# Attention's eviction order, and a place in the third projection bank for the convolution's ninth transposed block

## The edit

In attention ScalarE now evicts the first two groups of a block before the exponentials of the next block, and the third after them; the output columns of block 0 are evicted before the exponentials of block 2, and the next head's queries are rounded within block 8, not at the end of block 7. VectorE takes the remainders in the matching order: two groups, then the inverse and the normalisation of the next block, then the third. In the convolution the ninth transposed block goes to the 128 columns that a projection leaves free in its third bank (`last_block`), so TensorE's wait for the copy out of bank 6 goes; a wait ahead of a projection's third tile guards that place.

```diff
@@ attention, ScalarE
-                        evacuate(h, j, 0)
+                        ng = len(groups(j))
+                        for n in range(min(2, ng)):
+                            evacuate(h, j, n)
                         if j % 2 == 0 and j + 1 < NB:
                             exps(h, j + 1)
-                        for n in range(1, len(groups(j))):
+                        if more and j == NB - 1:
+                            rounded_queries(h + 1)
+                        for n in range(2, ng):
                             evacuate(h, j, n)
+                        if j == 0:
+                            out_cols(h, j)
                         if j % 2 == 0 and j + 2 < NB:
                             exps(h, j + 2)
                         if more and j == 4:
                             rounded_weights(h + 1)
-                        if more and j == NB - 2:
-                            rounded_queries(h + 1)
-                        if j % 2 == 0:
+                        if j and j % 2 == 0:
                             out_cols(h, j)
@@ attention, VectorE
-                        rest_of_group(h, j, 0)
+                        ng = len(groups(j))
+                        for n in range(min(2, ng)):
+                            rest_of_group(h, j, n)
                         if j % 2 == 0 and j + 1 < NB:
                             inverse(h, j + 1)
-                        if j:
-                            rest_of_group(h, j, 1)
-                        if j % 2 == 0 and j + 1 < NB:
                             normalise(h, j + 1)
-                        if j:
-                            rest_of_group(h, j, 2)
+                        if more and j == NB - 1:
+                            rest_of_queries(h + 1)
+                        for n in range(2, ng):
+                            rest_of_group(h, j, n)
...
-                        if more and j == NB - 2:
-                            rest_of_queries(h + 1)
@@ convolution
+        def last_block(v):
+            return PS[:, 3 * (v % 2) + 2, TILE:TILE + P]
...
                     for t in range(NT):
+                        if t == NT - 1 and not first and turned:
+                            pe.wait_ge(td_ok, 8 * i + 2 * v - 2)
...
                     for b in range(NB):
-                        if b == 8:
-                            pe.wait_ge(td_ok, 8 * i + 2 * v + 1)
-                        last = pe.transpose(PS[:, 6 + b // 4 % 2, P * (b % 4):P * (b % 4) + P], act_[:, v % 2, cols(b)], g.ident[:])
+                        out = PS[:, 6 + b // 4, P * (b % 4):P * (b % 4) + P] if b < 8 else last_block(v)
+                        last = pe.transpose(out, act_[:, v % 2, cols(b)], g.ident[:])
...
-                        project(i, v)
+                        project(i, v, turned=kind != "c" or v == 1)
...
-                    dve.tensor_copy(tok[:, v % 2, 8], PS[:, 6, 0:P]).then_inc(td_ok, 1)
+                    dve.tensor_copy(tok[:, v % 2, 8], last_block(v)).then_inc(td_ok, 1)
```

More of the change, by code:

```diff
@@ L2155, in _, with project @@
             def _(pe):
-                def project(i, v, first=False):
+                def project(i, v, first=False, turned=True):
                     pe.wait_ge(lo_ok, 4 * i + v + 1)
```

## The program it belongs to

```python
# attention, 8 heads; 128 context tokens read context keys, 1024 latent tokens read 1152 keys
s = (q_nope @ k_nope.T + q_rope @ k_rope.T) * ATTN_SCALE
p = softmax(s, axis=-1)
o = p @ v
# Mamba-2 mixer: projection to 3072 channels, depthwise convolution over 3 tokens, SiLU
zxbcdt = h @ w_in
xbc = silu(centred_depthwise_conv(zxbcdt[..., D_INNER:D_INNER + CONV_DIM], conv_w, conv_b))
x, b_in, c_in = split(xbc)
```

## Baseline

| what | value |
|---|---|
| time, median of 3 runs | 3984.31 us (3980.92 to 3984.36) |
| profiled execution | 3981.62 us, span 3980.0 us |
| mean granted TensorE clock | 0.944 |
| TensorE busy | 3555.7 us, 89% |
| VectorE busy | 1411.6 us, 35% |
| ScalarE busy | 1207.1 us, 30% |
| attention's transposes, first to last | 231.7 to 756.8 us |
| convolution's transposes, first to last | 2100.5 to 2372.8 us |

### Its profile

How to read it: one execution, slowest core, us unless ns; L and a number is a source line. 1 busy time by engine, 2 the same in 40 slices (tenths; PEclk the granted TensorE clock), 3 DMA queues, 4 the chain that set the end, 5 groups by cost and what they waited for, 6 DMA issues and landing times. The chain is left out here.

```text
span 3980.0 us, 59985 instructions
## 1 busy us (share of the span) xinstructions
PE 3555.7 (89%) x23251; PEld 3038.9 (76%) x23251; DVE 1411.6 (35%) x2313; ACT 1207.1 (30%) x1968; POOL 1196.5 (30%) x771
## 2 busy tenths in 40 slices
PE   5989999786899999997999997798897499999996
PEld 3588888774898999987989994466454499999995
DVE  2246566525211111114004447887442611111112
ACT  2134444412222222314212220365222223322232
POOL 0100000100444545542110015797000045555442
PEclk8999999996899999998999998899998599999998
DMA  7110000036888888863222247854532478778885
GB/s 300 46 37 9 11 9 7 32 108 248 296 292 292 295 293 295 293 236 125 77 71 73 78 127 289 307 195 161 192 148 105 172 263 290 277 277 290 294 290 195
DMA packets 336637, 735.82 MB, mean 185 GB/s; under 512 B 24733, under 2 KB 82546, under 8 KB 317746
## 3 DMA queue, kind: packets, MB, share of 16 engines
q1 hardware_dynamic: 300160, 630.60, 43.6%
q0 software_dynamic: 25504, 73.15, 6.3%
q10 hardware_dynamic: 10898, 31.07, 2.0%
HBM read 635.78 MB, written 98.99 MB: 185 GB/s over the span
## 5 line engine op out<-in xcount | busy, mean ns | idle before, releaser
L1660 POOL TENSOR_TENSOR moe_wd_lo<-moe_wd,moe_wd_hi 128x2048 fp32r<-128x2048 f32 x128 | 575.4, 4527 | 21.9 <-ACT moe_wd_hi L1761 21.2
L1719 PE MATMUL banks<-moe_xT,mix_wg 128*128 128x144 f32 x4096 | 521.9, 287 | 3.4 <-ACT moe_xT L1755 3.4
L1719 PEld LDWEIGHTS banks<-moe_xT,mix_wg 128*128 128x128 f32 x4096 | 514.4, 191 | 6.9 <-issue 4.2
L1719 PE MATMUL banks<-moe_xT,mix_wu 128*128 128x144 f32 x4096 | 517.5, 286 | 0.0
L1719 PEld LDWEIGHTS banks<-moe_xT,mix_wu 128*128 128x128 f32 x4096 | 508.2, 190 | 0.0
L1823 DVE TENSOR_TENSOR moe_hid_p<-moe_sg,banks 128x96 f32<-128x96 f32 (+1 forms) x96 | 23.3, 243 | 934.0 <-ACT moe_sg L1777 934.0
L1761 ACT CAST moe_wd_hi<-moe_wd 128x2048 fp32r<-128x2048 f32 x128 | 236.6, 1897 | 35.5 <-DMA moe_wd<-in_moe_w_down 35.1
L99 PE MATMUL banks<-moe_wd_hi,moe_hid_hi 128*128 128x512 f32 x512 | 205.8, 402 | 0.0
L100 PE MATMUL banks<-moe_wd_lo,moe_hid_hi 128*128 128x512 f32 x512 | 202.5, 395 | 0.0
L101 PE MATMUL banks<-moe_wd_hi,moe_hid_lo 128*128 128x512 f32 x512 | 202.5, 395 | 0.0
L99 PE MATMUL banks<-h_hi,conv_w_hi 128*128 128x384 f32 x576 | 195.4, 339 | 7.6 <-DVE conv_w_lo L2253 6.8
(11 more groups left out here) (447 smaller groups left out, 7347.3 us busy)
## 6 DMA issues: line engine op xcount, KB each, us to landing
mix_wg<-in_moe_w_gate SPq DMA_DIRECT2D x64, 2048.0 KB, 7.9
mix_wu<-in_moe_w_up SPq DMA_DIRECT2D x64, 2048.0 KB, 13.0
moe_wd<-in_moe_w_down SPq DMA_DIRECT2D x64, 2048.0 KB, 18.4
d_hin<-states_h ACTq DMA_DIRECT2D x18, 1024.0 KB, 8.9
ssd_hin<-d_hin SPq DMA_DIRECT2D x18, 1024.0 KB, 7.8
topk_m_w<-in_w_mod SPq DMA_DIRECT2D x16, 1024.0 KB, 8.2
wo_whole<-in_w_mod SPq DMA_DIRECT2D x12, 1024.0 KB, 7.7
room<-d_xs SPq DMA_DIRECT2D x10, 1024.0 KB, 8.7
```

Source lines behind the costliest of these rows:

```text
L1660: pool.tensor_tensor(wd_lo[:, half, ks], wd[:, half, ks], wd_hi[:, half, ks].bitcast(F32), ALU.subtract).then_inc(dlo_ok, 1)
L1719: last = pe.matmul(PS[:, bank, CAP * (f - a):CAP * (f - a + 1)], w[:, f // 4, k, P * (f % 4):P * (f % 4) + P], xT[:, k, :], start=(k == 0) ...
```

## A guess before measuring

The prediction took TensorE to bound both stages, its standstills being what counts; 17 us from the convolution plus 9 us from attention made 26 us, so 3958 us, with a range of 3946 to 3971 us.

## Timing with the edit

Faster: a run takes 0.67% less time than it did.

The changed kernel took 3956.62 us (median of 4 runs, 3953.54 to 3960.21) against 3984.34 us before: ratio 0.9933, 95% interval 0.9915 to 0.995, that is 20 to 34 us less. The profiled execution has a span of 3951.9 us and a mean granted clock of 0.945.

What follows compares the result with a forecast made beforehand.

Steps and rivals of the forecast that it cites:

- The convolution's term: Convolution: ninth transpose waits for VectorE's bank 6 copy, next projection issues late; 0.85 us in each of 20 blocks, 17 us.
- The value products: Attention, even blocks: they wait for the second group's remainder behind the next block's exponentials; 12 us by starts, most removed.
- What was taken back: Attention: an earlier TensorE meets the later output columns and VectorE's chain, which take back about half.
- Block 0's columns: Attention, block 1: evicting them earlier frees one transpose group, but the following one still waits behind block 2's work; given nothing.
- The total of 9 us: Attention's whole gain as counted, after output columns and VectorE's chain take back about half.
- The queries' rounding: Attention: moving it into block 8 may remove some of the transposes' 8.3 us of waits for remainders.
- The way to the other side: Exponentials delay normalisation and output columns 1 us in some 24 block pairs, convolution gives only 10 us: 3998 us; slower 0.04.

Runs made afterwards that it cites:

- both moves undone: Changed kernel with the next head's queries rounded at block 7's end and block 0's output columns evicted after block 2's exponentials again: 3969.91 us, one run.

## Review

### Why the prediction was right

The forecast was 3958 us as 17 us from the convolution and 9 us from attention; 3956.62 us was measured. **The main cause is TensorE's wait ahead of the ninth transpose in each of the convolution's 20 turned blocks: 15 us. The second is attention's waits ahead of the value products, 0.92 us a head, which with the first head's stretch at the lower clock gone makes 9 us.**

**The convolution's term was mis-sized, its mechanism right.** The prediction held that the ninth transpose waits for VectorE's copy and the next projection is then issued late; it took 0.85 us from one channel block and multiplied by 20. By its own starts the next projection came 0.93 us late there (at 2202.51 us, against 2201.58 us without the wait), and the block in fact took 1.04 us longer than one does after the change. Over all 20 blocks the time from projection to projection sums to 36.6 us before (1.66 to 2.13 us) and 21.5 us after (1.07 or 1.08 us): 15.1 us, 0.755 us a block. The block that it had read was one of the three longest, with a late issue of 0.24 us that the other 17 do not have. That it lies on the path held: with the convolution's change alone the kernel was 13.3 us faster (interval of the ratio 0.9954 to 0.9979). That the wait is the cause, and not the new place, is shown: with the ninth block in the third bank and the wait put back, the stretch of copies out of the projection banks took 322.1 us again, against 307.3 us without the wait. The Trainium skill, "PSUM — Partial Sum Buffer", section "PSUM bank collisions raise a hardware error", asks to guard PSUM with semaphores by bank, not by address. Both kernels do so, and no run leaves a guard out: before, the ninth transpose went to the bank that VectorE was still copying from, and waited in all 20 blocks; the guard of the new place, two projection tiles later, has no wait in the trace.

**The value products: right.** That they wait for a remainder which stands behind the next block's exponentials, at nearly 0.7 us each by starts and 12 us in all, came out: 0.70 us less at block 2 and at block 4 of a head, one wait of 0.3 us left of 18, and 12.7 us over the eight heads by starts.

**What was taken back: near in size, and the cause in part open.** The prediction let an earlier TensorE meet the output columns and VectorE's chain, for about half of the gain. Of 1.5 us a head, 0.6 us came back as a wait for block 4's output columns, which stand behind ScalarE's rounding of the next head's weights, an order that the change left as it was and that the prediction does not mention. Evicting those columns ahead of the rounding shortened a head by only 0.10 us (67.44 to 67.34 us): the wait moved to a remainder of block 5, for which VectorE had stood idle 0.77 us until ScalarE made the copy right behind the rounding. The last head has no weights to round and waits at neither place; it gains at block 6's value products too, gives 0.60 us back at block 6's columns, and ends 1.5 us shorter.

**Block 0's columns: "I give that nothing" was the step that failed.** The prediction gave no time to evicting block 0's output columns earlier, since the next transpose group would wait all the same. By the waits it was right: the second transpose group of block 1 starts 1.57 us earlier, and the third then waits 1.59 us. But with these columns alone put back behind block 2's exponentials, seven heads take 478.1 us, against 472.1 us with the whole change and 479.7 us before: the move is worth 6.0 us once two groups go first. Without it two waits of 1.06 and 1.40 us stand close together, and in five of seven heads the granted clock then falls to about 0.51 and TensorE's products take 0.32 us, not 0.17 us, for some 2 to 3 us. With it, no head loses its clock. The kernel before paid this in its first head alone (69.50 us, granted clock 0.50, against 68.37 us), so 1.2 us of attention's 9.1 us is that dip.

**The total of 9 us is partly luck.** Measured, it is 12.7 us at the value products, less 4.8 us taken back (0.60 us in eight heads), plus the 1.2 us of the clock. Half of the forecast's 12 us would be 6 us, and the prediction does not say where its other 3 us come from.

The Trainium skill, "TensorE: Matmul & The Clock Gate", section "HAM oscillation — how this bites in real kernels", describes a kernel whose waits for DMA between short stretches of work put the clock back to its lower level each time. With the late columns the trace agrees only in part: the clock is 0.51 in the stretch right behind two waits, but these are waits of 1.06 and 1.40 us for other engines, and it fell in five of seven heads, not each time.

**The queries' rounding: "may remove some" gave nothing.** Moving it into block 8 was to shorten transposes' waits for remainders. From block 7 to the next head the kernels before and after run alike to 0.02 us. These waits, 8.3 us in 10 times, are still in the changed kernel's 21.0 us; the rest are block 1's eight waits of 1.59 us.

**The way to the other side,** 3998 us, needed exponentials, now behind the second eviction, that delay normalisation and output columns by 1 us in each block pair. It did not come about. In head 3 the exponentials of block 3 do start later in the head (20.82 against 20.16 us), but block 3's normalisation starts earlier (22.37 against 22.58 us), and so do the columns of block 2 (26.09 against 26.34 us) and block 4 (37.69 against 38.62 us). TensorE waits for the latter because it comes earlier still.

The parts make 9.1 + 15.1 = 24.2 us of the 27.7 us between the medians, and the interval of 20 to 34 us holds that; the difference is no more than unchanged stages vary between two executions.

What stays open: why, with the same two waits, the kernel before keeps its clock in heads 1 to 6 and the kernel with late columns loses it in five of seven; and what a head would take with the rounding of the weights out of the way.

### What to carry to other kernels

Price a wait by the starts of the work around it, over all its occurrences: idle notes of 0.38 us on average (7.7 us in 20) stood for 0.75 us here, and the one block that was read in detail was longer than the mean. A wait for a bank can go when a few columns of another, already emptied bank can take the last piece; put its guard far enough behind that it finds the copy done (here two projection tiles, no wait). A wait that is removed only to be met again one step later can still be worth time: look at the granted clock behind it, since where the idle time lies can cost more than its sum. And when a moved piece of work makes a wait move with it, ask what the new wait stands behind: it can be the same piece of work.

### What the runs showed of the hardware that was not expected

Attention's idle time by the wait table fell only from 38.9 us (12.7 + 9.4 + 8.5 + 8.3) to 36.2 us (21.0 + 8.5 + 6.4 + 0.3), while the stage became 9.1 us shorter. And two kernels with nearly the same table of waits, 34.4 us with both moves undone (17.6 + 8.5 + 8.3) and 36.2 us in the changed one, differ by 6.4 us over seven heads the other way, through the granted clock: the heads that kept it take 67.4 us in both. With block 0's columns late the clock fell in five of seven heads behind a stretch in which TensorE was busy for 1.50 of 3.00 us; in the other two heads, and in heads 1 to 6 of the kernel before, the same waits left it at 1.00, and so did 1.41 of 3.00 us in the changed kernel. No run shows what tells these apart.
